# Eight experts in a loop of sixteen halves, with the frames of six experts sent through DRAM

**Trace summary.** One profiled execution on the slowest core, in us unless ns is written; L12 is line 12 of the kernel. 1 busy time (PEld: TensorE's weight loads), 2 busy tenths in 40 slices (PEclk: granted clock), 3 DMA queues, 4 the chain that ended last, 5 costly groups with the idle time before them and its releaser, 6 DMA issues.

```text
span 1943.6 us, 41940 instructions
## 1 busy us (share of the span) xinstructions
PE 1773.7 (91%) x18837; PEld 1367.0 (70%) x18837; DVE 344.2 (18%) x888; ACT 241.2 (12%) x509; POOL 67.9 (3%) x74
## 2 busy tenths in 40 slices
PE   5787889878999998999998889899989898989997
PEld 3566777756777776778776777677767676767774
DVE  2324566521000002022111120000000000000002
ACT  2411222100000001122110020001010000000001
POOL 0000000013000000000000000000000000000060
PEclk9788999779999998899989879899999998999999
DMA  4122112009444343333332259799979797989993
GB/s 134 33 76 54 34 33 65 1 22 332 141 130 140 108 149 111 117 110 119 119 108 87 83 196 413 278 410 352 421 286 411 288 404 306 386 314 386 380 414 143
DMA packets 162331, 393.24 MB, mean 202 GB/s; under 512 B 8960, under 2 KB 94503, under 8 KB 162112
## 3 DMA queue, kind: packets, MB, share of 16 engines
q1 hardware_dynamic: 151398, 364.20, 50.1%
q0 software_dynamic: 6352, 21.09, 3.1%
q10 hardware_dynamic: 4490, 6.57, 1.1%
HBM read 371.14 MB, written 20.69 MB: 202 GB/s over the span
## 4 chain that ended last, share of the span: by engine, by line
PE 87%; DVE 5%; issue 3%; ACT 2%; DMA 2%; DVEq 0%; SPq 0%; ACTq 0%
PE ps L507 27%; PE ps L1011 23%; PE ps L1033 11%; PE ps L841 4%; PE ps L984 3%; DMA ring<-in_ffn_w 1%; PE ps L1038 1%; PE ps L631 1%; PE ps L526 1%; PE ps L700 1%; PE ps L765 1%; PE ps L753 1%; DVE rsc L1400 1%; PE ps L920 1%; PE ps L916 1%
## 5 line engine op out<-in xcount | busy, mean ns | idle before, releaser
L507 PE MATMUL ps<-hT,ring 128*128 128x288 f32 x1792 | 460.4, 420 | 32.1 <-DVE hT L1403 9.7
L1011 PEld LDWEIGHTS ps<-hx,xring 128*64 128x64 f32 x11264 | 442.7, 140 | 15.4 <-issue 14.8
L1011 PE MATMUL ps<-hx,xring 128*64 128x88 f32 x11264 | 447.2, 244 | 6.9 <-issue 6.9
L507 PEld LDWEIGHTS ps<-hT,ring 128*128 128x128 f32 x1792 | 352.1, 198 | 135.5 <-issue 29.3
L1033 PE MATMUL ps<-xring,gx_ 128*32 128x512 f32 x1440 | 209.2, 593 | 11.5 <-DVE gx_ L1400 11.5
L1034 PE MATMUL ps<-xring,gx_ 128*32 128x512 f32 x480 | 209.0, 593 | 0.0
L1033 PEld LDWEIGHTS ps<-xring,gx_ 128*32 128x32 f32 x1440 | 57.8, 110 | 148.1 <-issue 133.9
L1400 DVE TENSOR_TENSOR gx_<-xsil,ps 128x352 f32<-128x352 f32 (+2 forms) x48 | 20.7, 486 | 587.8 <-PE ps L1011 587.8
L841 PE MATMUL ps<-gT,ring 128*128 (+1 forms) x352 | 85.6, 407 | 0.7 <-DVE gT L1400 0.7
L841 PEld LDWEIGHTS ps<-gT,ring 128*128 128x128 f32 x352 | 66.9, 190 | 19.4 <-DVE gT L1400 1.1
L507 PE MATMUL ps<-yR,ring 128*128 128x288 f32 x256 | 66.6, 425 | 6.8 <-DVE yR L1400 6.8
(11 more groups left out here) (374 smaller groups left out, 1448.0 us busy)
## 6 DMA issues: line engine op xcount, KB each, us to landing
xring<-in_moe_w SPq DMA_DIRECT2D x128, 1408.0 KB, 8.4
xring<-in_moe_w SPq DMA_DIRECT2D x48, 1536.0 KB, 10.3
ring<-in_ret_w_in SPq DMA_DIRECT2D x24, 1024.0 KB, 5.1
ring<-in_ffn_w SPq DMA_DIRECT2D x22, 1024.0 KB, 5.4
xring<-in_moe_w SPq DMA_DIRECT2D x16, 1024.0 KB, 9.9
ring<-in_ab_w_in SPq DMA_DIRECT2D x24, 512.0 KB, 3.8
y_rows<-yx POOLq DMA_DIRECT2D x33, 352.0 KB, 13.2
ring<-in_ffn_w SPq DMA_DIRECT2D x22, 512.0 KB, 3.3
```

Of the source, the lines that this page charges most:

```text
L507: ins = nc.tensor.matmul(out, w[:, k, c0:c0 + m], rhs[:, k, :], start=start and k == 0, stop=stop and k == ks - 1)
L1011: ins = nc.tensor.matmul(ps[m:m + 64, bank, c0 + c * CAP:c0 + (c + 1) * CAP], w[:, x, (b0 + c) * P + m:(b0 + c) * P + m + 64], hx[:, k, :] ...
```

**Starting point.**

- time, median of 3 runs: 1943.17 us (1935.49 to 1951.27)
- profiled execution: 1945.26 us
- its span, first to last instruction: 1943.6 us
- PE busy: 1773.7 us (91%)
- DVE, ACT, POOL busy: 344.2, 241.2, 67.9 us
- mean granted TensorE clock: 0.937
- DMA: 393.24 MB, mean 202 GB/s

**Task.**

```python
def moe_swiglu(h, router, w1, w3, w2):
    probs = jax.nn.softmax((h @ router).astype(jnp.float32), axis=-1)
    top_p, top_i = lax.top_k(probs, TOP_K)
    top_p = top_p / jnp.sum(top_p, axis=-1, keepdims=True)
    gates = jnp.sum(jax.nn.one_hot(top_i, N_EXPERTS, dtype=jnp.float32) * top_p[..., None], axis=-2)
    gates = gates.astype(h.dtype)
    out = jnp.zeros_like(h)
    for e in range(N_EXPERTS):
        out = out + gates[..., e:e + 1] * swiglu(h, w1[e], w3[e], w2[e])
    return out
```

**Patch.**

**One loop of 16 halves.** PE's two nested loops become one `Fori(0, 2 * NEXP)` over halves. The gather leaves it: all experts' frames are made ready ahead of the loop and kept in `hx_next` (seven experts) and `hx` (the first). During the second half of each turn, once PE has done its `half_up`, ACT copies the next expert's frames from `hx_next` to `hx` (128 x 704).

**Frames of six experts through DRAM.** Of the eight, the first two (`GATHERED`) are gathered by products as before. For the other six GpSimd scatters the frames' rows (`htok`) by six indirect DMAs into a second DRAM buffer `x_rows`, ACT loads a block of 88 rows for each expert, and PE turns it by 8 transposes an expert. The evacuation from PSUM is shared by DVE (first four blocks) and ACT (last four). The row numbers are computed earlier and in another way, before the number of rounds. `x_rows` is zeroed in the same loop as `y_rows`, now 66 writes.

**y by half.** Every half starts its banks afresh (`start` on the first product, the three clearing matmuls are gone), and ACT and DVE read y out after each half and add it in `yx`. `half_down` waits until the y of the half before has been read.

**Smaller parts.** DVE's multiplication into `gx_` waits for the columns of its own unit (`x_up`), no longer for all of `half_up`. At the end the first group's norm is finished between the additions of the second and third.

```diff
-ZEROED = 16 * (6 + 1 + NEXP * MAX_ROUNDS)
+ZEROED = 16 * (6 + 2 * (1 + NEXP * MAX_ROUNDS))
...
+GATHERED = 2
...
+        hx_next = sb("hx_next", [P, NEXP - 1, KD, CAP], X)
...
+            def turn_rows(e):
+
+                for k in range(KD):
+                    ins = nc.tensor.transpose(ps[:, 2 * (e % 4) + k // 4, (k % 4) * CAP:(k % 4 + 1) * CAP], xt[0:CAP, e - GATHERED, k * P:(k + 1) * P], K("ident", 0, CAP)[0:CAP])
...
+                        if q == 7 and u < 2:
+                            ins.then_inc(sem["x_up"], 1)
                     ins.then_inc(sem["slot_free"], 1)
 
-            def half_down(turn, h):
-
-                half = turn * 2 + h
+            def half_down(half):
+
+                pe.wait_ge(sem["x_y"], half + 1)
...
-            t["x_give"].next(pe)
-            gather()
             n_rounds = count_rounds(pe)
             with pe.Fori(0, n_rounds) as r:
-                with nc.Fori(0, NEXP, engines=[mybir.EngineType.PE], hint_back_edge=True) as e:
-                    turn = r * NEXP + e
-                    enter(turn, X_PER, 0)
-                    t["x_y"].next(pe)
-                    for bank in LENT:
-                        nc.tensor.matmul(ps[:, bank, 0:1], K("ident"), K("before", 0, 1), start=True, stop=True, skip_group_check=True)
-                    with nc.Fori(0, 2, engines=[mybir.EngineType.PE], hint_back_edge=True) as h:
-                        half_up(turn, h)
-                        half_down(turn, h)
-                    t["x_give"].next(pe)
-                    gather()
...
+                pe.wait_ge(sem["x_y"], r * 16 + 1)
+                pe.wait_ge(sem["x_read"], r * 48 + 3)
+                for e in range(GATHERED):
+                    pe.wait_ge(sem["x_give"], r * GATHERED + (e + 1))
+                    gather(r, e)
+                for e in range(GATHERED, NEXP):
+                    if e == GATHERED:
+                        pe.wait_ge(sem["x_rows"], r * (16 * (NEXP - GATHERED)) + 16 * (NEXP - GATHERED))
+                    if e >= 4:
+                        pe.wait_ge(sem["x_h"], r * (3 * NEXP) + (e - 3))
+                        pe.wait_ge(sem["x_kept"], r * NEXP + (e - 3))
+                    turn_rows(e)
+                with nc.Fori(0, 2 * NEXP, engines=[mybir.EngineType.PE], hint_back_edge=True) as h:
+                    half = pe.snap(r * (2 * NEXP) + h)
+                    pe.wait_ge(sem["x_h"], r * (3 * NEXP) + h + NEXP)
+                    pe.wait_ge(sem["x_kept"], r * NEXP + NEXP)
+                    half_up(half)
+                    half_down(half)
...
+            act.wait_ge(sem["stored"], ZEROED + 16 * 6)
             with act.Fori(0, count_rounds(act)) as r:
+                for e in range(GATHERED, NEXP):
+                    act.dma_start(xt[0:CAP, e - GATHERED, :], X_ROWS[bass.ds(r * NEXP + (e + 1), 1)][0]).then_inc(sem["x_rows"], 16)
+                for e in range(NEXP):
+                    act.wait_ge(sem["x_taken"], r * 16 + (2 * e + 2))
+                    A((hx_next[:, e - 1] if e else hx)[:, 4:8, :], ps[:, 2 * (e % 4) + 1, 0:4 * CAP].rearrange("p (k n) -> p k n", k=4), ACT.Copy).then_inc(sem["x_h"], 1)
...
-                    act.wait_ge(sem["y_stored"], turn * 16 + 16)
-                    act.wait_ge(sem["stored"], ZEROED)
-                    act.wait_ge(sem["slot_free"], turn * TAKEN + (RINGX + TAKEN))
-                    A(yx[:, 512:D], ps[0:CAP, 7, :], ACT.Copy)
-                    for g in range(3):
-                        ins = A(yq[32 * g:32 * g + 32, :], ps[TILES:P, LENT[g], :], ACT.Copy)
-                    t["x_shift"].made(ins)
-                    keep_frames()
+                        if h == 0:
+                            act.sem_inc(sem["x_h"], 1)
+                            act.wait_ge(sem["y_stored"], turn * 16 + 16)
+                        else:
+                            act.wait_ge(sem["slot_free"], turn * TAKEN + (RINGX + 12 * h + 8))
+                            A(hx[:, :, :], hx_next[:, bass.ds(e % (NEXP - 1), 1)][:, 0], ACT.Copy).then_inc(sem["x_h"], 1)
+                        act.wait_ge(sem["slot_free"], turn * TAKEN + (RINGX + 12 * h + 12))
+                        if h == 0:
+                            A(yx[:, 512:D], ps[0:CAP, 7, :], ACT.Copy)
+                        else:
+                            act.wait_ge(sem["x_y"], turn * 2 + 2)
+                        for g in range(3):
+                            ins = A(yq[32 * g:32 * g + 32, :], ps[TILES:P, LENT[g], :], ACT.Copy)
+                        ins.then_inc(sem["x_shift"], 1)
...
                     for h in range(2):
-                        dve.wait_ge(sem["slot_free"], turn * TAKEN + (RINGX + 12 * h + 8))
                         for u, (c0, nb) in enumerate(UNITS):
-                            dve.wait_ge(sem["x_silu"], turn * 6 + (3 * h + u + 4))
+                            if u < 2:
+                                dve.wait_ge(sem["x_up"], turn * 4 + (2 * h + u + 1))
+                            else:
+                                dve.wait_ge(sem["slot_free"], turn * TAKEN + (RINGX + 12 * h + 8))
+                            dve.wait_ge(sem["x_silu"], turn * 6 + (3 * h + u + 3))
...
             with pool.Fori(0, 1 + NEXP * MAX_ROUNDS) as i:
                 pool.dma_start(Y_ROWS[bass.ds(i, 1)][0], yx[:, :]).then_inc(sem["stored"], 16)
+                pool.dma_start(X_ROWS[bass.ds(i, 1)][0], yx[:, :]).then_inc(sem["stored"], 16)
...
+            for j in range(2):
+                for g, (g0, n) in enumerate(GROUPS):
+                    pool.indirect_dma_start(x_rows[:, :], bass.IndirectOffsetOnAxis(ap=row[0:n, g, j:j + 1], axis=0), htok[0:n, g, :], None).then_inc(sem["stored"], 16)
```

159 lines of the change are left out of this document (76 added, 83 removed).

**Forecast.** PE was taken as the bound, losing its time between turns, with DMA close behind. Experts -103, start +17, zeroing +16 and end -7 gave -77 us from 1945.26; with the median 2.1 lower, 1867 us, range 1851 to 1893.

**After the run.** Run time went down by 3.7%.

| | before | after |
|---|---|---|
| time, median | 1947.22 us (4 runs, 1935.49 to 1953.09) | 1873.92 us (4 runs, 1869.16 to 1875.54) |
| profiled execution | 1945.26 us | 1872.59 us |
| its span | 1943.6 us | 1870.9 us |
| mean granted TensorE clock | 0.937 | 0.938 |
| DMA | 393.24 MB, mean 202 GB/s | 408.93 MB, mean 219 GB/s |

The kernel is faster by 3.7%: the ratio of after to before is 0.9627, with a 95% interval of 0.9574 to 0.9679. The forecast was 1867 us, in a range of 1851 to 1893.

What follows compares the result with a forecast made beforehand.

Steps and rivals of the forecast that it cites:

- Halves: Experts' loop: stalls between turns, slow starts and DVE's wait go; 41.75 us a half, -103 us in all.
- The first half: First half of the experts: 43.0 us instead of 45.3, without DVE's wait and with the clock up when it begins.
- DVE's wait: Between `half_up` and `half_down`: PE's 0.72 us wait for DVE's product goes; if it stayed, 11 us more, 1878.
- The branch rival: Flat loop's back branch stalls too: 9.1 us each, 137 us at all 15, 2004 us; chance 8%.
- DMA as the bound: Rival in the halves: below about 420 GB/s DMA sets the half; 1877 us at 412, 1898 at 400; chance 18%.
- The start: Ahead of the experts' loop: two gathers, 48 transposes and waits take 28.7 us against 11.6, +17 us (+13.5 to +22.5).
- the second gather: Gather of expert 1 ahead of the loop: 8 us, between 5.6 at the high clock and 10.5 at the low.
- The way through DRAM: Frames of six experts ahead of the loop: loaded with 8 us of cover; late, or DVE's wait staying, 6%.
- Zeroing: Layer 0's SwiGLU: doubled zero writes, 11.9 to 23.8 MB, slow the weights' queue and make PE wait, +16 us (+10 to +20).
- The sentence that nothing gives it back: On the zeroing's +16 us: nothing hides it or gives it back, since PE is the bound after it too.
- The end: After the last half: last products start earlier, -4.8 us, and group 0's norm finishes earlier, -2; -7 us (-5 to -8).

Runs made afterwards that it cites:

- a_warm: Kernel after with nine extra products of 512 columns that nothing reads, ahead of waits on TensorE: 1864.19 us, ratio 0.9577.
- b_zero66: Kernel before with its zeroing loop doubled, 33 more writes to a second DRAM buffer that nothing reads: 1974.44 us, ratio 1.0115.

**Why the prediction was right, and where it was not.**

The sum, in the profiled executions: experts 772.1 to 671.7 (-100.4, forecast -103), start +20.0 (+17), everything up to the end of the `final_w` products +10.8 (the zeroing's +16), end -3.0 (-7). Together -72.7, forecast -77. The sum came this near in part by luck: halves, start and end came out 3, 3 and 4 us worse than forecast, and 5 us better ahead of the experts, where the clock of this one execution helped (see the paragraph on zeroing). Three slips in the working are small: 1945.26 - 77 - 2.1 is 1866 and not 1867; the start's 28.7 us include the wait ahead of the first gather, today's 11.6 leave it out (1.16 us), so that the working gives +16 and not +17; and the old turn's body has 445 products, since the three that clear belong to it.

**Halves.** The term of a clean half was right: 41.6 us measured in place of the 41.75 taken. The text had moved it a little towards DMA's rate of the earlier trace rows, and DMA kept up with PE. Two sizes were off. The first half took 45.56 us and not 43.0, because the step took the clock to be up when it began: it rose only about 1184 us (0.50 up to there, 0.99 after), and one wait on issue of 0.94 us stands in it. One half took 2.1 us more, where six indirect reads of y run on GpSimd beside the weights; the forecast had no term for that. The rest, 14 halves by 0.15 us, goes the other way.

**DVE's wait** went as worked out, and putting it back cost 0.8 us a half. **The branch rival** was held at 8% for the wrong reason. The text argued that only the body has to stay at hand, and laid the old stall to the turn's longer body. The runs show that the hint decides first (146 us of waits without it), and then whether code stands around an inner loop; a flat body of 450 products goes back as free as one of 418. That the flat loop would be clean was right, but length alone was not why the old turn stalled.

**DMA as the bound** did not come: PE was busy 83.00 us of 83.00 in clean halves, a wait put back into PE lengthened them, and the 1,408 KB transfers landed in 10.2 us (1270 to 1353 us) and 9.5 us (1480 to 1560), so not later and later. Only in the one half with GpSimd's reads did PE wait for weights.

**The start.** The step that failed is the second gather: I took 8 us, since the clock should rise in it; it took 10.54 at the low level, the end that I had named. The run with eight gathers stood at the low level for all of their 91 us; the run with dense products ahead brings them to 5.5 us. The wait on issue ahead of the first gather was 2.87 us and not 1.3. The transposes took 7.25 us (7 taken). The way through DRAM never showed: the loads were issued from 1150.93 us on, and PE asked at 1170.47. In a_warm the last of them landed 18.0 us after the `final_w` products' end; after asks 24.6 us behind it, so the cover was some 7 us (an estimate from these two) of the 8 worked out, and it is used up when the gathers run at the high level (2.5 us of wait).

**Zeroing.** The mechanism stands: adding it alone to before gives 15.0 us of waits, after has 14.9 (12.4 in its repetition), and spreading it leaves 2.5. The rates were as taken: 263 GB/s for the zeros and 85 for the weights, 450 to 530 us. But before had 2.3 us of such waits already, so the waits grew by 12.6. Two things were left out: the products at a lower clock behind the waits, about 5 us, and 2.4 us that the SwiGLU starts late (472.37 against 470.00), with 1.02 us of waiting for `in_ab_w_out`. Together they make the 20.3 us by which the second part starts late; in the repetition it is 14.9 (659.25 against 644.40). The sentence that nothing gives it back holds where the clock is alike: in the repetition 14.8 of 14.9 us are left at the router (1119.73 against 1104.97), in b_zero66 19.3 of 20.7. In the profiled run of after only 12.0 of 20.3 are (1116.93). The granted clock in the retention layers lay differently, here before, after and the repetition of after, in the same two windows:

```profile
760.00:830.00 70.00, 70.00 (x281) 53.40 (x280) 9.02 (x15) 11.01 (x18) 2.20 (x3) 0.90 0.34 113
...
965.00:1045.00 80.00, 73.46 (x294) 55.87 (x292) 20.92 (x29) 12.31 (x18) 1.45 (x2) 0.89 0.32 105
```

```profile
760.00:830.00 70.00, 67.60 (x296) 51.83 (x297) 12.88 (x23) 10.26 (x18) 2.94 (x4) 1.00 0.36 121
...
965.00:1045.00 80.00, 80.00 (x346) 61.40 (x346) 16.41 (x23) 15.24 (x22) 1.45 (x2) 0.99 0.32 106
```

```profile
760.00:830.00 70.00, 70.00 (x277) 53.20 (x276) 7.66 (x14) 9.87 (x17) 2.94 (x4) 0.89 0.36 120
...
965.00:1045.00 80.00, 80.00 (x322) 61.25 (x321) 16.40 (x23) 12.84 (x21) 1.45 (x2) 0.91 0.31 100
```

After and its repetition are the same program, and their clocks differ by 0.11 and 0.08 in these windows. So these some 8 us are not the change's; what sets them is open.

**The end.** The step that failed is a term put at nothing: that the last products would keep their length. They start 2.86 us after the last half, as worked out (-4.65 of -4.8), but PE stands idle for 2.08 us ahead of them, the clock is 0.52, and they take 10.56 us where the earlier trace rows has 5.51 (+5.05). Removing work between two dense parts took the clock away from the second. What stands behind the products became shorter, 7.2 us in place of 10.7 (-3.4), in part because the norm now runs beside the slow products. In a_warm, where three added products bring them back to 5.43 us, that stretch takes 9.2 us, so that finishing group 0 earlier is worth about 1.5 of the 2 us taken, and last half to end takes 17.9 us, against 20.6 in after and 23.7 before.

**What to carry to other kernels.**

In these runs a hinted loop went back for nothing when it was flat, or when nothing stood around its inner loop. Before judging a body's length, look at the hint and at what code stands around an inner loop, and count the packets of the instruction queue. A background write costs by its burst, not its bytes: paced beside the consumer's progress, 11.9 MB cost 2 us in place of 15 to 21. When work is taken out ahead of short or narrow products, ask for the granted clock that they will then run at; at the end three unread wide products gave back 2.7 us (20.6 to 17.9).

**What the runs showed of the hardware that was not expected.**

- Eight gathers in a row ran at a granted clock of 0.50 throughout, 91 us; behind wide products the same gather ran at the high level, 5.5 us in place of 10.5. The first half after the gathers and transposes began at 0.50 and stood at 0.99 from 1184 us on.
- The hint on a back branch was worth 146 us of idle time in 15 passes, and cut the instruction queue from 168 packets to 33.
- Two nested hinted loops had 1.2 us of waits on issue in all; with three products ahead of the inner loop and 24 behind it they had 28.4 us and 79 packets in place of 33.
- DMA reads of weights held 419 GB/s over two halves with a share of 1.02, and 406 GB/s beside the six indirect reads, where PE lost 2.1 us.
- Zero writes took 23.7 and 24.6 us to land while 71% of the DMA share was theirs (21.00 MB of 27.82 in 80 us).
